# Hybrid block with a routed mixture of experts: expert rooms filled in parts, and a new order of ScalarE's work on the heads

### What does this kernel compute?

```python
z = jnp.einsum('bhqd,bhkd->bhqk', qb, kp) * scale
log_1m = jnp.where(mask, jax.nn.log_sigmoid(-z), 0.0)
after = lax.cumsum(log_1m, axis=3, reverse=True) - log_1m
w = jnp.where(mask, jnp.exp(jax.nn.log_sigmoid(z) + after), 0.0)
outs.append(jnp.einsum('bhqk,bhkd->bhqd', w, vp))
...
mixed = jnp.concatenate([rms_norm(y_ssm, g_out_ssm[l]), rms_norm(y_att, g_out_att[l])], axis=-1)
h = h + mixed @ w_out[l]
h = h + moe_ffn(rms_norm(h, g_ffn[l]), w_router[l], router_bias[l], e_w1[l],
                e_w3[l], e_w2[l], s_w1[l], s_w3[l], s_w2[l])
...
# in moe_ffn, for every expert: gate is 0 outside the token's 8 experts
act = jax.nn.silu(a) * b * gb.astype(xb.dtype)[..., None]
shared = swiglu(ht, s_w1, s_w3, s_w2)
return (routed + shared).reshape(bsz, seq, d)
```

### What was edited?

The upper half of room 6 and a quarter of room 5 are loaded once the attention's projections are done (`opa_done` 4), the rest of what was loaded there once the state projections are done. Room 4 is loaded in three parts, as the shared expert's up projection has read the part of `sh13` that lies there; for that the projection takes the input slices of both token halves in turn, and two new signals (`sh_part`) and a new semaphore (`pair_in`) go with it. ScalarE's `shared_silu(0)` stands behind the copies of `pgT`. In the loop over heads, the copy of the second half of v (`evac_v(1)`) stands behind the weights of head 2 in place of those of head 1, so that exp/log of head 4 and the weights of head 2 are ahead of it; exp/log of head 5 stands behind the weights of head 3.

```diff
+            sp.wait_ge(S["opa_done"], 4)
+            sp.dma_start(room13[6][:, 2048:4096], w13v[EB, :, 2048:4096]).then_inc(S["pair_in"], 16)
+            sp.dma_start(room13[5][:, 1024:2048], w13v[EB + 2, :, 1024:2048]).then_inc(S["fifth_in"], 16)
             sp.wait_ge(S["ops_done"], 4)
-            load13(6, EB)
-            sp.dma_start(room13[5][:, 0:2048], w13v[EB + 2, :, 0:2048]).then_inc(S["fifth_in"], 16)
+            sp.dma_start(room13[6][:, 0:2048], w13v[EB, :, 0:2048]).then_inc(w13_in[6], 16)
+            sp.dma_start(room13[5][:, 0:1024], w13v[EB + 2, :, 0:1024]).then_inc(S["fifth_in"], 16)
+            sp.wait_ge(S["sh_part"], 1)
+            sp.dma_start(room13[4][:, 0:2048], w13v[EB + 1, :, 0:2048]).then_inc(S["pair_in"], 16)
+            sp.wait_ge(S["sh_part"], 2)
+            sp.dma_start(room13[4][:, 2048:3072], w13v[EB + 1, :, 2048:3072]).then_inc(S["pair_in"], 16)
             sp.wait_ge(S["sh_up"], 2)
-            load13(4, EB + 1)
+            sp.dma_start(room13[4][:, 3072:4096], w13v[EB + 1, :, 3072:4096]).then_inc(w13_in[4], 16)
             sp.wait_ge(S["rest_ready"], 1)
...
                 if k == KT - 1:
                     last.then_inc(S["sh_up"], 1)
+                elif a == 1 and k in (3, 5):
+                    last.then_inc(S["sh_part"], 1)
...
             shared_up(0, range(0, 2))
             router_logits(1)
-            shared_up(0, range(2, KT))
             shared_up(1, range(0, 2))
+            shared_up(0, range(2, 4))
+            shared_up(1, range(2, 4))
+            shared_up(0, range(4, 6))
...
-            shared_up(1, range(2, 5))
+            shared_up(1, range(4, 6))
+            shared_up(0, range(6, 7))
...
-            shared_up(1, range(5, KT))
+            shared_up(0, range(7, KT))
+            shared_up(1, range(6, KT))
...
+                if isinstance(before, int) and before == 0 and p == 0:
+                    pe.wait_ge(S["pair_in"], 48)
                 if isinstance(before, int) and before == 0 and p == 1:
-                    pe.wait_ge(S["fifth_in"], 16)
+                    pe.wait_ge(S["fifth_in"], 32)
...
             for h in range(NH):
-                if 2 <= h < NH - 2:
+                if 2 <= h < NH - 2 and h != 3:
                     exp_log(h + 2)
                 weights(h)
-                if h == 1:
+                if h == 2:
                     evac_v(1)
+                if h == 3:
+                    exp_log(h + 2)
...
-            shared_silu(0)
-
             act.wait_ge(S["pgT_done"], 1)
             copy(pgT[:, 0:4, :], ps[7][0:E, :].rearrange("p (w t) -> p w t", w=4))
             copy(pgT[:, 4, :], ps[2][0:E, 0:128]).then_inc(S["pgT_evac"], 1)
+            shared_silu(0)
             shared_silu(1)
```

More of the change, by code:

```diff
@@ L277, in build @@
         pos_b, gate_b = (w.rearrange("p (a e) -> p a e", a=2) for w in (pos_b, gate_b))
-        names = """xT_in x_in nat_in params_in d_in bc_in wu_lo wu_hi wq_in wk_in wv_in wo_in glu_in last13_in last_in sh_in fifth_in part_in up_part wr_in bias_in
+        names = """xT_in x_in nat_in params_in d_in bc_in wu_lo wu_hi wq_in wk_in wv_in wo_in glu_in last13_in last_in sh_in pair_in fifth_in part_in up_part wr_in bias_in
         rsx_ready ident_ready negtri_ready iota_ready trib_ready onesb_ready lower_ready
@@ L288, in build @@
         opa_done oa_added ops_done h_ready h_part ssh_ready rsh_ready hs_ready hT_done hT_act hT_dve p1_ready rest_ready p2_ready parts_ready lg_done scores_ready mask_ready pos_done slots_ready pgT_done pgT_evac selx_ready
-        extra_done route_ready P_ready PG_ready slots_copied rx_ready cnt_done first_done dve_chain pool_chain sh_up sh_silu sh_act sh_T sh_actT shd_done acc_added
+        extra_done route_ready P_ready PG_ready slots_copied rx_ready cnt_done first_done dve_chain pool_chain sh_part sh_up sh_silu sh_act sh_T sh_actT acc_added
         gath_done xa xd gt_done gm_act gm_dve up_done silu_done act_ready t_done actT_ready down_done
```

### What does the profiler show before the change?

How to read it: one execution, slowest core, us unless ns; L and a number is a source line. 1 busy time by engine, 2 the same in 40 slices (tenths; PEclk the granted TensorE clock), 3 DMA queues, 4 the chain that set the end, 5 groups by cost and what they waited for, 6 DMA issues and landing times.

```text
span 622.9 us, 9890 instructions
## 1 busy us (share of the span) xinstructions
PE 581.7 (93%) x3954; PEld 265.0 (43%) x3954; DVE 252.7 (41%) x674; ACT 133.6 (21%) x288; POOL 17.7 (3%) x48
## 2 busy tenths in 40 slices
PE   4999879999999998899979999999999999999775
PEld 1455456656544434434424434343434434343321
DVE  7999971447752332232331423323222314233122
ACT  3343655204222111102101212120202111120101
POOL 5000012000000000000000000000000000000000
PEclk9999999999999999999999999999999999999989
DMA  8944464995389999999999999999999999999992
GB/s 347 429 174 158 51 167 150 425 390 204 118 312 425 428 420 396 426 431 421 429 422 426 428 421 427 417 424 422 425 427 422 431 419 428 418 431 425 425 404 100
DMA packets 27100, 224.96 MB, mean 361 GB/s; under 512 B 6432, under 2 KB 6432, under 8 KB 9248
## 3 DMA queue, kind: packets, MB, share of 16 engines
q1 hardware_dynamic: 26880, 224.08, 87.8%
q10 hardware_dynamic: 176, 0.26, 0.1%
HBM read 222.11 MB, written 1.05 MB: 358 GB/s over the span
## 4 chain that ended last, share of the span: by engine, by line
PE 74%; DVE 11%; DMA 9%; ACT 2%; issue 1%; SPq 0%; POOL 0%; DVEq 0%; ACTq 0%
PE bank L671 72%; DMA ring<-in_e_w 5%; DVE ring L1395 4%; DMA wreg<-in_e_w 3%; DVE reg_c L1395 3%; PE bank L1045 2%; DMA ring<-in_x_turned 1%; ACT reg_c L1171 1%; DVE wreg L1395 1%; DVE small L1395 1%; PE bank L1072 1%; DVE ring L1401 0%; DVE reg_ab L1395 0%; DVE small L1540 0%; ACT wreg L1171 0%
## 5 line engine op out<-in xcount | busy, mean ns | idle before, releaser
L671 PE MATMUL bank<-ring,wreg 128*32 128x512 f32 (+1 forms) x1264 | 249.4, 600 | 6.0 <-DMA ring<-in_e_w 3.8
L671 PE MATMUL bank<-wreg 128*32 128x512 f32 (+4 forms) x441 | 143.3, 586 | 2.1 <-DMA wreg<-in_e_w 1.2
L671 PEld LDWEIGHTS bank<-ring,wreg 128*32 128x32 f32 (+1 forms) x1264 | 71.1, 120 | 114.1 <-issue 113.0
L1395 DVE TENSOR_TENSOR wreg<-wreg,bank 128x256 f32<-128x256 f32 x28 | 11.8, 422 | 173.3 <-ACT wreg L1322 173.3
L671 PE MATMUL bank<-wreg,reg_ab 128*128 128x512 f32 (+1 forms) x192 | 76.6, 546 | 0.0
L671 PE MATMUL bank<-reg_ab,wreg 128*64 128x512 f32 (+2 forms) x192 | 70.8, 559 | 0.9 <-DVE reg_ab L1635 0.9
L671 PE MATMUL bank<-reg_d 128*128 128x512 f32 x136 | 63.2, 604 | 2.9 <-DVE reg_d L1834 2.9
L671 PE MATMUL bank<-side,wreg 128*32 128x512 f32 (+1 forms) x146 | 57.1, 588 | 2.1 <-DMA ring<-in_e_w 2.1
L1395 DVE TENSOR_TENSOR acc<-acc,bank 128x512 f32<-128x512 f32 x68 | 46.8, 688 | 28.4 <-PE bank L671 27.3
L1171 ACT ACTIVATE reg_d<-bank 128x512 f32<-128x512 f32 (+1 forms) x46 | 22.0, 479 | 157.1 <-PE bank L671 93.4
L671 PEld LDWEIGHTS bank<-wreg 128*32 128x32 f32 (+4 forms) x441 | 39.0, 122 | 38.8 <-issue 37.7
(11 more groups left out here) (193 smaller groups left out, 381.9 us busy)
## 6 DMA issues: line engine op xcount, KB each, us to landing
ring<-in_e_w SPq DMA_DIRECT2D x37, 2048.0 KB, 21.6
ring<-in_e_w SPq DMA_DIRECT2D x48, 1024.0 KB, 21.0
wreg<-in_e_w SPq DMA_DIRECT2D x16, 2048.0 KB, 21.2
reg_ab<-in_e_w SPq DMA_DIRECT2D x8, 2048.0 KB, 21.5
side<-in_e_w SPq DMA_DIRECT2D x9, 1024.0 KB, 18.2
wreg<-in_e_w SPq DMA_DIRECT2D x9, 1024.0 KB, 17.5
wreg<-in_w_in SPq DMA_DIRECT2D x3, 2048.0 KB, 22.8
wreg<-in_w_out SPq DMA_DIRECT2D x1, 4096.0 KB, 13.9
```

Of the source, the lines that this page charges most:

```text
L671: return nc.tensor.matmul(out_, lhsT, rhs, start=start, stop=stop, **kw)
L1395: return nc.vector.tensor_tensor(out_, a, b, op)
```

### What were the times without the change?

| | |
|---|---|
| time, median of 3 runs | 622.78 us (622.74 to 623.18) |
| profiled execution, its own time | 624.88 us |
| its span in the trace | 622.9 us |
| TensorE busy | 581.7 us, 93% |
| VectorE busy | 252.7 us, 41% |
| ScalarE busy | 133.6 us, 21% |
| DMA, mean over the span | 361 GB/s, 224.96 MB |
| chain that ended last, by engine | TensorE 74%, VectorE 11%, DMA 9%, ScalarE 2% |

### What was predicted before the run?

A ScalarE and TensorE loop was taken to set the heads' pace, and DMA to run without pause from 187 us, moving with its gates. Sum: 622.8 - 1.98 - 0.2 = 620.6 us, range 619.0 to 622.0.

### Did it help?

The edit hardly moved the run time (-0.38%).

The kernel with the change took 621.5 us as the median of 18 runs, beside 624.31 us for the kernel before in runs on the same chips. The ratio is 0.9962, 95% interval 0.9951 to 0.9973: 2.4 us less, with an interval of 1.7 to 3.1 us. (The two medians are 2.8 us apart.

A forecast was written before the change was run, and what follows sets the result against it.

The forecast's parts named there:

- The wait in the heads: Loop over heads: reordered ScalarE work fills its idle 6.02 us, so TensorE's 1.98 us wait before the last scores goes.
- The term that was too small: Heads, six matmuls at 91.70: 2.07 us against 1.14 at a lower granted clock; some tenths may return, 0.2 us counted.
- That VectorE would move along: Heads: clamp of head 6 and the scan's last pieces hang on the same scores and move with them; no separate size.
- The rooms filled in parts: Room loads moved from 145 and 165 us: nothing queues at VectorE's gate, read as 172.3 us, so earlier bytes buy nothing.
- The end moves with the gates: From 187 us: DMA runs at 422 GB/s without pause; the end moves as far as the gates, by the heads' gain.
- The risk that was named: Shared expert's first half, 1.28 us table load: late for VectorE and every gate, DMA gap, 624.3 us; chance of slower 0.05.

### Why was the prediction right in its course and short in one term?

The main cause of the measured gain is the order of ScalarE's instructions in the loop over heads. With that order alone the kernel took 621.9 us beside 623.82 us, ratio 0.9964 (0.9950 to 0.9978), as with the whole change, 0.9962 (0.9951 to 0.9973). With the expert rooms filled in parts alone, and the heads as before, the ratio was 1.0002 (0.9991 to 1.0013).

**The wait in the heads.** The prediction said that ScalarE's idle 6.02 us ahead of the copy of v could hold exp/log of head 4 and the weights of head 2, and that TensorE's wait of 1.98 us for the weights of head 3 would go. It did: ScalarE's idle time is 2.87 us after, the weights of head 3 ran at 86.90 right behind the copy, and TensorE began the last pair's scores with no wait. In the kernel before, head 4's exponential had its data long before it ran:

```profile
81.97 0.56 DVE L1398 TENSOR_SCALAR reg_d<-bank 128x384 f32<-128x384 f32 x1
...
87.58 0.51 ACT L1239 ACTIVATE reg_d<-reg_d 128x384 f32<-128x384 f32 x1
```

VectorE had head 4's clamped scores ready at 82.5 us, but the exponential ran at 87.58, because the copy of v stood ahead of it in ScalarE's queue. The Trainium skill states this order in "PSUM — Partial Sum Buffer", section "Engine vs sequencer instructions": the queue of ScalarE is strict FIFO. The trace agrees, with those 5.1 us.

**The term that was too small.** The prediction put 0.2 us on what the granted clock would give back, without adding it up, and took TensorE to be dense behind the scores. Beside the wait of 1.98 us, the traces show 0.80 us more. The scores of the last pair went from 1.17 to 0.92 us, the six matmuls behind them from 2.07 to 1.14 us and the first state-space outputs from 1.61 to 1.25 us. That is 1.54 us at a higher clock. Against it stands a wait that the prediction did not have: TensorE now reaches these outputs before VectorE's scan is done and waits 0.74 us. The sum is 1.98 + 1.54 - 0.74 = 2.78 us, where the prediction had 2.18.

**What was luck in the number.** The predicted 620.6 us is 0.9 us under the measured 621.5. Its starting point, 622.78 us, was 1.5 us under the 624.31 us that 18 runs gave, and its gain of 2.2 us was 0.6 us under the 2.8 us between the medians. The two errors partly cancelled.

**That VectorE would move along.** It did. The clamp of head 6 and the last pieces of the scan come behind the scores of the last pair, and the outputs that need the scan began 2.42 us earlier with the new order alone (91.29 in place of 93.71 us).

**The rooms filled in parts.** The prediction said that loading the rooms' free parts earlier buys nothing, since the next transfer waits until VectorE has the rest of h (h less its bf16 copy) at 172.3 us and nothing is queued there. In the kernel before, DMA moved 0 GB/s from 172.2 to 173.0 us, so the queue was empty. With the rooms' part alone the DMA engines moved 143 GB/s in place of 32 from 154 to 165 us, 75 in place of 300 from 165 to 172, and nearly the same from 172 us on; from 139 to 187 us it was 10.1 MB beside 10.0 MB. The kernel took 623.84 us beside 623.82. Earlier bytes were worth nothing here, as the transfer behind the gate had no queue to be freed from.

**The end moves with the gates.** From 187 us on DMA runs with no pause, at 422 GB/s to 300 us in the kernel before and 421 after. The 2.78 us of the heads passed through the projections, the router and the first batch unchanged, and the timed gain of 2.4 us (1.7 to 3.1) holds it. The semaphores that gate the loads and TensorE's own work moved by the same amount, so the runs do not tell which of the two carries it to the end. The profiled spans alone would tell 4.2 us, of which 0.97 us lay ahead of the heads. What is left over lies behind 187 us: from the matmuls of the second batch to VectorE's last addition it was 427.8 us before, 427.4 with the whole change, 426.3 with the heads' order alone and 426.3 with the rooms alone. That spread of 1.6 us between single executions does not follow the change, and where it comes from stays open.

**The risk that was named.** The shared expert's first half, made later and with its table load of 1.28 us ahead of it, was said to fall just behind its copies and close to its need. VectorE's product of that half waited less than 0.1 us for it (its predecessor ended at 161.61 us and it began at 161.69), and VectorE's next copies began at 163.40 us in place of 167.15, as much earlier as everything else. It cost nothing that is seen here.

### What carries over to other kernels?

An engine that takes its instructions in order waits at the head of its queue for all that stand behind it: look for a long idle time there, ask what behind it had its data, and put that ahead. Move first what lies on the loop that another engine waits for. The two moves here were each worth 1.4 to 1.6 us and together 2.2, since they shorten one wait and either of them alone restores the clock behind it. Where a later stage is bound by DMA, an earlier transfer was worth nothing here, where the gate behind it opened when it did and its queue was empty; the end moved when the work ahead of the gates, and with it the gates, came earlier.

### What did the runs show of the hardware?

In the heads the lower clock came behind the long wait only. These are windows of 1 us (columns as in the other windows; the clock is the third number from the end). In both kernels here TensorE waited 1.98 us, until 90.6 us. First the kernel before, then the kernel with the rooms' part alone:

```profile
91.00:92.00 1.00, 1.00 (x9) 0.75 (x6) 0.20 (x1) 0.19 (x1) 0.00 (x0) 0.57 0.99 426
```

```profile
91.00:92.00 1.00, 1.00 (x11) 0.80 (x8) 0.45 (x1) 0.19 (x1) 0.00 (x0) 1.00 0.95 410
92.00:93.00 1.00, 0.98 (x5) 0.68 (x3) 1.00 (x3) 0.82 (x2) 0.00 (x0) 0.53 0.92 393
93.00:94.00 1.00, 0.67 (x28) 0.65 (x32) 0.89 (x3) 0.70 (x2) 0.18 (x1) 0.50 0.93 393
94.00:95.00 1.00, 1.00 (x31) 0.59 (x16) 0.87 (x2) 0.53 (x2) 0.64 (x3) 0.50 0.99 418
95.00:96.00 1.00, 1.00 (x15) 0.57 (x4) 0.00 (x0) 0.62 (x1) 0.71 (x2) 0.76 1.02 434
```

The granted clock went to 0.50, the level of 1.2 GHz in place of 2.4, only when TensorE was at work again: at 91.1 us in the kernel before, about 0.5 us after the wait, and at 92.1 us with the rooms' part alone, about 1.5 us after it. In both it was back at 1.00 some 3.4 us later. In the kernel with exp/log of head 5 moved alone, where the wait was 0.92 us, the same stretch reads:

```profile
91.00:92.00 1.00, 0.51 (x5) 0.32 (x3) 1.00 (x3) 0.97 (x3) 0.00 (x0) 1.00 1.07 459
92.00:93.00 1.00, 0.75 (x39) 0.56 (x43) 0.89 (x3) 0.61 (x2) 0.28 (x1) 1.00 0.95 410
93.00:94.00 1.00, 1.00 (x19) 0.75 (x13) 0.78 (x2) 0.61 (x2) 0.64 (x3) 1.00 0.91 385
```

So half of TensorE's wait removed took away all of its slow stretch: the wait and the clock behind it have to be counted together. With the wait of 1.98 us the fall came in both traces; with 0.92 us, 0.54 us or none it came in none of four. These are single traces of each kernel, and at which length of the wait the fall sets in was not measured. The Trainium skill's page "TensorE: Matmul & The Clock Gate", Part 1, names the two levels as 1.2 and 2.4 GHz, set by how busy the engine has lately been; the 0.50 and 1.00 of these rows agree with that.
